# Attention outputs with the values stationary and probabilities scaled ahead of turning, in a two-layer hybrid decoder trunk

### What is the reference?

```python
# A and B, per block of 128 queries; G = 4 query heads share one key-value head
p = exp(s - m); p = p / (sum(p) + exp(sink - m))      # B: without the sink
o = einsum("bnhgqk,bnkhd->bnqhgd", p, v).reshape(B, T, Hq * Dh)
# all branches
up = einsum("btnc,ncd->btnd", stack([o_a, o_b, o_c, o_d]), w_branch)
x += (sum(sigmoid(gates) * up)) @ w_out
# then cross-attention to 256 memory tokens, then a dense FFN (layer 0) or top-2-of-8 experts (layer 1)
```

### Which lines change?

`outs_of` swaps its operands: the values of one key-value head (128 keys x 64) are stationary, and the turned probabilities of its four query heads (4x128 columns) stream past; the two key-value heads write to the two halves of the output partitions. The output is then already turned, with its 512 channels in another order, and the turning of A and B (`branch_t`, 8 instructions each per layer) falls away. The rows of the weights of A and B are loaded in the matching order, in two DMAs of 64 partitions each. As the queries now lie along the free axis, the scaling by the inverse sums can't follow the product: `soft_end` multiplies all probabilities by it ahead of the turning, and `probs_of` waits for that. `soft_out` becomes a plain copy, and the split of A and B reads that copy.

```diff
             def soft_end(layer, g):
...
                 dve.reciprocal(sinv[:, :], ssum[:, :]).then_inc(sig.sem, 1)
+                dve.wait_ge(sig.sem, sig.at(layer, "inv"))
+                nk = P * (int(g[1]) + 1)
+                dve.tensor_tensor(scores[:, :, 0:nk], scores[:, :, 0:nk],
+                                  sinv[:, :].rearrange("p (h a) -> p h a", a=1).broadcast_to([P, 8, nk]),
+                                  ALU.mult).then_inc(soft_normed, 1)
             def soft_out(layer, g):
...
-                (dve.tensor_tensor(heads(dst, 8), heads(small(layer, name)[:, :], 8),
-                                          sinv[:, :].rearrange("p (h a) -> p h a", a=1).broadcast_to([P, 8, 64]),
-                                          ALU.mult)).then_inc(bank_sem(layer, name), 1)
+                dve.tensor_copy(o_buf[:, 1 if g[0] == "a" else 0, int(g[1]), :], small(layer, name)[:, :]).then_inc(bank_sem(layer, name), 1)
             def probs_of(layer, g):
                 t = int(g[1])
-                pe.wait_ge(soft_act[g].sem, soft_act[g].at(layer, "exp"))
+                pe.wait_ge(soft_normed, normed_at(layer, g))
             def outs_of(layer, g):
...
-                for h in range(8):
-                    for k in range(t + 1):
-                        ins = pe.matmul(b[:, h * 64:(h + 1) * 64], probs_t[:, h * (t + 1) + k, :],
-                                        v_ab[:, k, which, (h // 4) * 64:(h // 4) * 64 + 64], start=(k == 0), stop=(k == t))
+                for k in range(t + 1):
+                    for r in range(2):
+                        rows = slice(r * 64, r * 64 + 64)
+                        first = r * 4 * (t + 1) + k
+                        ins = pe.matmul(b[rows, :].rearrange("p (h n) -> p h n", h=4), v_ab[:, k, which, rows],
+                                        probs_t[:, first:first + 3 * (t + 1) + 1:t + 1, :], start=(k == 0), stop=(k == t))
# TensorE, no more turning of A and B
-                elif at == ("gateC0", 1):
-                    emptied(layer, "o_a1")
-                    branch_t(layer, "A", 1)
-                elif at == ("gateA1", 1):
-                    emptied(layer, "o_b1")
-                    branch_t(layer, "B", 0)
# VectorE, the split (ScalarE's copy to stat1[:, 0] is alike)
+            def split_branch(layer, letter, k0):
+                for t in range(NT):
...
+                    ins = dve.tensor_tensor(stat1[:, 1, k0:k0 + 4, cols], branch_of(letter, t),
+                                            f32_of(stat1[:, 0, k0:k0 + 4, cols]), ALU.subtract)
# SyncE, the weights of A and B
+                elif c.name[:3] in ("upA", "upB"):
...
+                    sp.dma_start(raw[0:64, n % SLOTS, :, :], rows[0]).then_inc(raw_landed[n % SLOTS], 16)
+                    sp.dma_start(raw[64:128, n % SLOTS, :, :], rows[1]).then_inc(up_landed[half], 16)
```

More of the change, by code:

```diff
@@ L329, in build @@
         kv_landed = [sem(f"kv_landed{i}") for i in range(2)]
+        up_landed = [sem(f"up_landed{i}") for i in range(2)]
         hi_done = sem("hi_done")
@@ L369, in build @@
                               if g[0] == "a" else ["max", "shift", "inv"]) for g in GROUPS}
+        soft_normed = sem("soft_normed")
+        branch_split = Signal(sem("branch_split"), ["A", "B"])
         soft_act = {g: Signal(sem(f"soft_act_{g}"), ["exp"] + (["sink exp"] if g[0] == "a" else [])) for g in GROUPS}
@@ L557, in heads, with branch_of, normed_at @@
             return ap.rearrange("p (h d) -> p h d", h=n)
+        def branch_of(letter, t):
+            return o_buf[:, 1 if letter == "A" else 0, t, :].rearrange("p (k n) -> p k n", k=4)
+        def normed_at(layer, g):
+            return layer * len(GROUPS) + GROUPS.index(g) + 1
         def f32_of(ap):
@@ L593, in load_planned @@
                         load_block((0, n), gu_source(dense_w_gu, 0, u, "gu".index(which), j))
+                elif c.name[:3] in ("upA", "upB"):
+                    branch, half = "ABCD".index(c.name[2]), int(c.name[3])
+                    rows = w_branch[layer, branch, :, half * 512:(half + 1) * 512].rearrange("(g m d) n -> g d m n", g=2, d=64)
+                    sp.wait_ge(block_used, number((0, n)) + 1)
+                    sp.dma_start(raw[0:64, n % SLOTS, :, :], rows[0]).then_inc(raw_landed[n % SLOTS], 16)
+                    sp.dma_start(raw[64:128, n % SLOTS, :, :], rows[1]).then_inc(up_landed[half], 16)
                 elif c.name == "kv":
@@ L819, in hi_planned @@
                     act.wait_ge(kv_landed[i], (layer + 1) * 16)
+                if c.name[:3] in ("upA", "upB"):
+                    act.wait_ge(up_landed[int(c.name[3])], (2 * layer + "AB".index(c.name[2]) + 1) * 16)
                 hi((0, n), c.n)
@@ L855, in split_rows, with split_branch @@
                                          small(layer, name)[:, :].rearrange("p (k n) -> p k n", k=4), ACT.Copy).then_inc(act_hi.sem, 1)
+            def split_branch(layer, letter, k0, user):
+                act.wait_ge(bank_sem(layer, f"o_{letter.lower()}1"), emptied_at(layer, f"o_{letter.lower()}1"))
+                act.wait_ge(block_used, chunk_at(layer, user))
+                for t in range(NT):
+                    act.activation(stat1[:, 0, k0:k0 + 4, t * P:(t + 1) * P], branch_of(letter, t), ACT.Copy).then_inc(act_hi.sem, 1)
             def split_pair(layer, name, dst, q):
@@ L1023, in work @@
                     exps(layer, "b0")
-                    for t in range(NT):
-                        split_rows(layer, f"tA{t}", stat1[:, 0, 0:4, :], t)
+                    split_branch(layer, "A", 0, "upD1")
                 elif at == ("upC0", 0):
@@ L1038, in work @@
                     gates_out(layer, "gateA1", "A0")
-                    for t in range(NT):
-                        split_rows(layer, f"tB{t}", stat1[:, 0, 4:8, :], t)
+                    split_branch(layer, "B", 4, "upC1")
                 elif at == ("upA1", 0):
@@ L1321, in split_rows @@
                                           f32_of(stat1[:, 0, k0:k0 + 4, cols]), ALU.subtract)).then_inc(bank_sem(layer, name), 1)
+            def split_branch(layer, letter, k0):
+                for t in range(NT):
+                    cols = slice(t * P, (t + 1) * P)
+                    dve.wait_ge(act_hi.sem, act_hi.at(layer, f"t{letter}{t}"))
+                    ins = dve.tensor_tensor(stat1[:, 1, k0:k0 + 4, cols], branch_of(letter, t),
+                                            f32_of(stat1[:, 0, k0:k0 + 4, cols]), ALU.subtract)
+                ins.then_inc(branch_split.sem, 1)
             def split_pair(layer, name, dst, q):
@@ L1452, in soft_end @@
                 dve.reciprocal(sinv[:, :], ssum[:, :]).then_inc(sig.sem, 1)
+                dve.wait_ge(sig.sem, sig.at(layer, "inv"))
[3 more added lines that the diff above has]
+                                  ALU.mult).then_inc(soft_normed, 1)
             def soft_out(layer, g):
                 name = f"o_{g}"
-                dve.wait_ge(soft_dve[g].sem, soft_dve[g].at(layer, "inv"))
                 dve.wait_ge(small_full.sem, full_at(layer, name))
@@ L1459, in soft_out @@
                     dve.wait_ge(small_full.sem, full_at(layer, "tC1"))
-                dst = o_buf[:, 1 if g[0] == "a" else 0, int(g[1]), :]
-                (dve.tensor_tensor(heads(dst, 8), heads(small(layer, name)[:, :], 8),
-                                          sinv[:, :].rearrange("p (h a) -> p h a", a=1).broadcast_to([P, 8, 64]),
-                                          ALU.mult)).then_inc(bank_sem(layer, name), 1)
+                dve.tensor_copy(o_buf[:, 1 if g[0] == "a" else 0, int(g[1]), :], small(layer, name)[:, :]).then_inc(bank_sem(layer, name), 1)
             def retention_decayed(layer):
@@ L1605, in work_of @@
                     soft_end(layer, "b0")
-                    for t in range(NT):
-                        split_rows(layer, f"tA{t}", 0, t)
+                    split_branch(layer, "A", 0)
                 elif at == ("upC0", 0):
@@ L1624, in work_of @@
                 elif at == ("gateA1", 1):
-                    for t in range(NT):
-                        split_rows(layer, f"tB{t}", 4, t)
+                    split_branch(layer, "B", 4)
                 elif at == ("upA1", 0):
@@ L2313, in ready @@
             def ready(layer, name, i):
-                needs = {("pu", 0): "h1", ("pu", 1): "h3", ("upD0", 0): "pooly1", ("upC0", 0): "tC1", ("upA0", 0): "tA1",
-                         ("upB0", 0): "tB1", ("out0", 0): "m1", ("out0", 1): "m3", ("xq0", 0): "c1", ("xq0", 1): "c3",
+                needs = {("pu", 0): "h1", ("pu", 1): "h3", ("upD0", 0): "pooly1", ("upC0", 0): "tC1", ("out0", 0): "m1", ("out0", 1): "m3", ("xq0", 0): "c1", ("xq0", 1): "c3",
                          ("xo0", 0): "xt1", ("xo0", 1): "xt3"}
@@ L2319, in ready @@
                     emptied(layer, needs[name, i])
+                elif name in ("upA0", "upB0"):
+                    pe.wait_ge(branch_split.sem, branch_split.at(layer, name[2]))
```

### Where does the old version spend its time?

How to read it: one execution, slowest core, us unless ns; L and a number is a source line. 1 busy time by engine, 2 the same in 40 slices (tenths; PEclk the granted TensorE clock), 3 DMA queues, 4 the chain that set the end, 5 groups by cost and what they waited for, 6 DMA issues and landing times.

```text
span 2025.0 us, 25503 instructions
## 1 busy us (share of the span) xinstructions
PE 1989.9 (98%) x9465; PEld 1659.1 (82%) x9465; DVE 1495.7 (74%) x1382; ACT 1258.9 (62%) x1241; POOL 109.3 (5%) x166
## 2 busy tenths in 40 slices
PE   7999999999999999999989999999999999999997
PEld 6788888888888888888877888888888888888885
DVE  6776665455555776766349989889888888888998
ACT  6466545453434565645546777777777777777776
POOL 3300000000000210000000000000000000000130
PEclk9999999999999999999989999999999999999999
DMA  7444555355555544466358999999999999999994
GB/s 261 155 155 149 162 187 171 125 185 189 187 187 177 171 162 146 146 200 225 126 186 325 393 401 367 382 391 362 394 377 393 366 388 382 366 392 380 387 403 157
DMA packets 194667, 539.61 MB, mean 266 GB/s; under 512 B 10072, under 2 KB 17312, under 8 KB 194592
## 3 DMA queue, kind: packets, MB, share of 16 engines
q1 hardware_dynamic: 192144, 529.68, 72.0%
q0 software_dynamic: 2448, 8.91, 1.1%
HBM read 530.17 MB, written 8.39 MB: 266 GB/s over the span
## 4 chain that ended last, share of the span: by engine, by line
PE 93%; DVE 3%; ACT 1%; issue 1%; SPq 1%; DMA 1%; POOL 0%; DVEq 0%; ACTq 0%
PE bank L2390 15%; PE bank L2392 15%; PE bank L2391 14%; PE bank L1986 14%; PE bank L1988 14%; PE bank L1987 14%; PE bank L2019 2%; PE bank L2445 1%; PE bank L2057 1%; PE bank L2140 1%; PE bank L2159 1%; PE bank L2037 1%; DVE expert_lo L1257 1%; SPq L568 1%; ACT w_hi L801 1%
## 5 line engine op out<-in xcount | busy, mean ns | idle before, releaser
L807 ACT ACTIVATE w_hi<-raw 128x2048 fp32r<-128x2048 f32 x341 | 637.5, 1922 | 118.8 <-DMA raw<-in_moe_w_gu 84.1
L1257 DVE TENSOR_TENSOR expert_lo<-raw,w_hi 128x2048 fp32r<-128x2048 f32 x284 | 638.8, 2291 | 15.3 <-ACT w_hi L807 14.9
L2390 PE MATMUL bank<-w_hi,stat 128*128 128x512 f32 x1344 | 528.1, 393 | 2.1 <-DVE expert_lo L1257 1.7
L2392 PE MATMUL bank<-w_hi,stat 128*128 128x512 f32 x1344 | 523.7, 390 | 0.0
L1986 PE MATMUL bank<-w_hi,stat 128*128 128x512 f32 (+1 forms) x1296 | 511.2, 394 | 5.1 <-DVE low_in_place L1238 4.7
L1238 DVE TENSOR_TENSOR low_in_place<-raw,w_hi 128x2048 fp32r<-128x2048 f32 (+1 forms) x162 | 368.7, 2281 | 184.9 <-ACT w_hi L801 184.5
L1988 PE MATMUL bank<-w_hi,stat 128*128 128x512 f32 (+1 forms) x1296 | 503.3, 388 | 0.0
L1987 PE MATMUL bank<-low_in_place,stat 128*128 128x512 f32 (+1 forms) x1296 | 502.6, 388 | 0.0
L2391 PE MATMUL bank<-expert_lo,stat 128*128 128x512 f32 x1120 | 435.9, 389 | 0.0
L801 ACT ACTIVATE w_hi<-raw 128x2048 fp32r<-128x2048 f32 (+1 forms) x162 | 307.0, 1904 | 161.3 <-DMA raw<-in_dense_w_gu 58.0
L2390 PEld LDWEIGHTS bank<-w_hi,stat 128*128 128x128 f32 x1344 | 252.4, 188 | 53.9 <-DVE expert_lo L1257 2.6
(11 more groups left out here) (290 smaller groups left out, 1200.3 us busy)
## 6 DMA issues: line engine op xcount, KB each, us to landing
raw<-in_moe_w_gu SPq DMA_DIRECT2D x224, 1024.0 KB, 7.6
raw<-in_moe_w_down SPq DMA_DIRECT2D x112, 1024.0 KB, 8.4
raw<-in_w_in SPq DMA_DIRECT2D x56, 1024.0 KB, 5.0
raw<-in_dense_w_gu SPq DMA_DIRECT2D x28, 1024.0 KB, 5.1
raw<-in_w_branch SPq DMA_DIRECT2D x16, 1024.0 KB, 5.1
raw<-in_w_xkv SPq DMA_DIRECT2D x16, 1024.0 KB, 5.2
raw<-in_dense_w_down SPq DMA_DIRECT2D x14, 1024.0 KB, 5.0
raw<-in_w_out SPq DMA_DIRECT2D x8, 1024.0 KB, 5.1
```

Of the source, the lines that this page charges most:

```text
L807: act.activation(expert_hi(b), expert_raw(b), ACT.Copy).then_inc(hi_done, 1)
L1257: dve.tensor_tensor(expert_low(b), expert_raw(b), f32_of(expert_hi(b)), ALU.subtract).then_inc(lo_done, 1)
L2390: pe.matmul(dst[:, :], x_hi, wh[:, at], start=start, stop=False)
L2392: ins = pe.matmul(dst[:, :], x_lo, wh[:, at], start=False, stop=stop)
```

### What were the times without the change?

| | |
|---|---|
| median of 3 runs | 2027.11 us (2027.08 to 2027.46) |
| profiled execution, its time / span | 2027.26 us / 2025.0 us |
| TensorE matmul busy | 1989.9 us (98%) |
| VectorE busy / ScalarE busy | 1495.7 us (74%) / 1258.9 us (62%) |
| TensorE's share of the chain that ended last | 93% |
| between 108 and 215 us: TensorE busy / granted clock | 107.0 of 107 us / 1.00 |
| between 108 and 215 us: VectorE busy | 76.6 us |
| VectorE, one split of a weight block (128x2048 elements) | 2281 ns |
| VectorE, maximum over 128x1024 elements | 1221 ns |
| TensorE, turning of b0's probabilities: start | 183.40 us |
| TensorE, scores of a1 (16 instructions of 64x256, row halves in turn) | 2.00 us from 140.24 us |

### Faster or slower?

Slower: a run takes 0.57% more time than it did.

The changed kernel takes 2038.23 us (2038.00 to 2040.37) against 2027.09 us: ratio 1.0057, 95% interval 1.0045 to 1.0068. It is 11.1 us slower, where 6 were forecast; the time lies inside the range of 2028 to 2040. The profiled execution is the slowest of the four (2040.37 us, span 2038.1); its start-up alone is 1.5 us longer than before.

The account below looks back on a forecast made before the run. TensorE was taken to bound the kernel where the change acts. Per layer, savings of 3.9 + 2.1 = 6.0 us stood against 9.1 us of waits: about 3 us lost, about 6 in all, giving 2033 us, range 2028 to 2040.

Parts of the forecast that it names:

- That TensorE bounds the kernel here: Attention groups: TensorE has no gap there, so time saved or lost in its queue goes straight to the end.
- What TensorE saves: Per layer, 3.9 us from the products with the values and 2.1 from not turning A and B: 6.0 us.
- the products save: Products with the values: 96 instructions of 64 columns become 24 of 512, 11.1 us become 7.2, saving 3.9 per layer.
- the missing turning: Turning of A and B: 16 of 24 instructions that take 3.1 us go away, saving 2.1 us per layer.
- The overlap of the column halves: Products in column halves overlap like scores in row halves: 3 slots for block 0, 5 for block 1, 7.2 us together.
- The waits: TensorE waits for the scaling before turning: a0 2.1 us, a1 4.8, b0 2.2, b1 none; 9.1 us per layer.
- each layer loses about 3 us and the kernel about 6: Attention parts: 9.1 us of waits against 6.0 us saved per layer, so the kernel loses about 6 us.
- The permuted weight rows in two DMAs: Weight blocks of A and B: the two DMAs have slack, as blocks are split five steps ahead.
- The way to the other side: Products far below 0.45 us slots, waits shortened by work moved up VectorE's queue: 3 us saved per layer, 2021 us; faster 0.07.

### Why the direction was right and the size too small

The main cause: multiplying the probabilities by the inverse sums ahead of their turning puts VectorE between the exponentials and TensorE, which had no slack there. The scaling takes 1.2 to 2.3 us, and in the longest waits (4.7 us, twice) another 2.3 us pass before it begins, while VectorE finishes the split of a weight block. TensorE waits 17.5 us in six places and then works on at half clock for a while, which costs another 6.1 us. With that scaling left out and the probabilities multiplied by a constant in ScalarE's copies, which run anyway, the changed kernel took 2015.4 us; with it, 2038.2; before the change, 2027.1.

- **That TensorE bounds the kernel here, so that what its queue loses or saves shows at the end: right.** Added to the kernel before, with the products and the turning of the outputs left as they were, the scaling made TensorE wait 15.7 us and work for 10.7 us at half clock, and the kernel took 2048.4 us, 21.3 more.
- **What TensorE saves: right, 6.0 us per layer forecast, 5.9 measured** from the times at which it finished its weight blocks. Two small errors cancel in that: the products save 4.1 us where 3.9 were forecast, the missing turning 1.8 where 2.1 were. The overlap of the column halves was underrated: judged by how instructions in row halves overlap, the 24 instructions of 512 columns should take 7.2 us per layer, and they are busy for 6.0. The blocks, however, ended only 4.1 us earlier, where the busy time fell by 5.1; why is not shown.
- **The waits: right.** For the attention groups a0, a1 and b0 (branch and token block) 2.1, 4.8 and 2.2 us were forecast, and 2.10, 4.68 and 1.99 us measured, with none for the fourth, b1. They could be read ahead because both ends were in the trace of the kernel before: when VectorE has the inverse, and when TensorE comes to the turning.
- **The step that failed: "each layer loses about 3 us and the kernel about 6".** This sum priced a wait of TensorE at its own length and put what follows a wait at nothing. The trace shows the granted clock at 0.50 after three of the six waits, over 12.2 us of work, which adds 6.1 us. With products without use put into the waits, the clock stayed at 1.00 in both attention parts and the time fell to 2033.1 us, which is what the sum had forecast for the kernel without such products. (The Trainium skill, TensorE: Matmul & The Clock Gate, Part 1, says that the clock has two rates, half and full, that half is the default and that activity releases it; the rows at 0.50 and 1.00 here agree with the two rates, and that half is the default no run here shows.)
- **The permuted weight rows in two DMAs: right, they cost nothing.** ScalarE waited longer for such blocks, 33.5 us in all for the branch weights where it was 13.1 before, but TensorE never waited for one. With the scaling left out and the constant in its place, the changed kernel was 11.8 us faster than before. That is as much as TensorE's savings alone, though not term by term: at b0 it still waited for the exponentials, 1.5 us in all by the loads, and about as much was gained outside the attention parts.
- **The way to the other side, cheaper products and shorter waits, did not come about.** The products were cheaper by busy time, but the waits stayed. Doing the scaling ahead of the weight split in VectorE's queue, which could shorten the waits at a0 and a1, was not tried.

### What carries over to other kernels?

Moving an operation to the other side of a matrix product also moves it to another place in the chain of engines; read from the trace when its input is ready and when the next engine comes for its output, and the new wait can be told to a few tenths of a microsecond. On TensorE, add to each wait of some microseconds what the engine may lose at half clock behind it; here 17.5 us of waits cost 23.6. If a wait can't be removed, work without use in it can pay: here nine f32 products of about 0.9 us per layer, put into the waits, made the kernel 5.2 us faster.

### What did the hardware show beyond that?

- The half clock is not tied to the length of a wait alone: after the wait at a0 it came in layer 0 (2.10 us) and not in layer 1, where a wait of 2.04 us cost 2.29 us in all. With the wait of 4.68 us at a1 it came in both layers, and lasted for 4.9 and 4.0 us of work. The four executions of the changed kernel spread over 2.4 us, with mean clocks of 0.989 to 0.993.
- It can set in late: at a0 in layer 0 TensorE was at work again and at 1.00 from 122.2 to 123.5 us, and fell to 0.50 only at 123.6. At a1 it fell inside the wait: its mean is 0.81 over the wait in layer 0, and it is 0.50 in the last 2.6 us of the wait in layer 1.
- 24 f32 instructions of 512 columns in two column halves took 0.25 us each. Over the whole width an instruction took 0.225 us for 256 columns, and ten of 512 columns, those put into the wait at a1, took 4.45 us.
- Splitting a weight block's load in two did not make it land sooner: in the changed kernel the median from issue to landing is 6.3 us for the half blocks of 512 KB of A and B and 5.0 us for the whole blocks of C and D. Why is not shown.
